# First loads with buffers of their own, and the bias table on GpSimd: the start of a hybrid decoder layer

### Which function is being tuned?

```python
def hybrid_mixer(x, w_in, f_bias, conv_w, w_out, rel_bias):
    proj = x @ w_in                      # 1024 x 1024 by 1024 x 3076
    ...                                  # split into q, k, v of three kinds, conv b, c, h, gates f
    out_a = stick_breaking_attention(sb_q, sb_k, sb_v)            # 4 heads of 64
    out_b = dilated_window_attention(dl_q, dl_k, dl_v, rel_bias)  # bias = rel_bias[t5_bucket(distance)]
    out_c = forgetting_attention(fx_q, fx_k, fx_v, log_f)
    out_d = short_gated_conv(cv_b, cv_c, cv_h, conv_w)
    return concatenate([out_a, out_b, out_c, out_d]) @ w_out

def reference(...):
    mix = hybrid_mixer(x, ...)
    x = layer_norm(DN_ALPHA * x + mix, ln1_g, ln1_b)
    ffn = (silu(x @ w_gate) * (x @ w_up)) @ w_down                # D_FF = 2816
    return layer_norm(DN_ALPHA * x + ffn, ln2_g, ln2_b)
```

### Which lines change?

The 15 loads of x and ks go into x_raw and ks_raw, which lie where k_parts, v_parts and pt_parts are used later, and wait for nothing; the ring of five starts with the weights after them. The bias table is built by GpSimd ahead of its other work, in blank_t and rest instead of probs. rel_bias and conv_w come transposed from the host. The other small loads come after the load of wq 1, and blank_t after the table's store. The low parts of ks 1 to 3 go from GpSimd to VectorE. The warm-up is 44 matmuls, not 26.

```diff
-WARM_START, WARM_LN = 26, 56
+WARM_START, WARM_LN = 44, 56
...
-        raw[n] = n % RAW_EARLY if n < first_late else (n - first_late) % (RAW_EARLY + RAW_LATE)
+    in_ring = [n for n, u in enumerate(units) if u[0] not in ("x", "ks")]
+    for n, u in enumerate(units):
+        if u[0] in ("x", "ks"):
+            raw[n] = RAW_EARLY + RAW_LATE + n
+        elif n < first_late:
+            raw[n] = in_ring.index(n) % RAW_EARLY
+        else:
+            raw[n] = (n - first_late) % (RAW_EARLY + RAW_LATE)
...
-    if u in (("ks", 0), ("wv", 0, 0)) or u[0] in ("x", "wd"):
+    if u == ("wv", 0, 0) or u[0] in ("ks", "x", "wd"):
         return "dve"
...
+        x_raw = sb(head_start, "x_raw", [P, KC, S])
+        ks_raw = sb(head_start, "ks_raw", [P, 4, HALF])
+        head_start.close()
         k_parts = sb(early, "k_parts", [P, 2, 2, S], F32R)
+        v_parts = sb(early, "v_parts", [P, ST, 2, 4, HD], F32R)
+        pt_parts = sb(early, "pt_parts", [P, 2, 4, 2, P], F32R)
...
         def raw_slot(n):
-            r = RAW[n]
+            r, u = RAW[n], UNITS[n]
+            if u[0] == "ks":
+                return ks_raw[:, u[1], :]
+            if u[0] == "x":
+                at = u[2] * HALF if u[2:] else 0
+                return x_raw[:, u[1], at:at + width(n)]
...
             def small_loads():
-                sp.dma_start(rel_t[:, :], rel_bias.rearrange("b h -> h b"), allow_slow_non_contiguous=True)\
-                  .then_inc(small_loaded, 16)
...
                     if n == 4:
+                        sp.dma_start(rel_t[:, :], rel_bias).then_inc(rel_loaded, 16)
+                    if UNITS[n] == ("wq", 1):
                         small_loads()
...
                 elif st == ("evac", "k", 0, 0):
                     sp.wait_ge(tab_ready, 1)
-                    sp.dma_start(tab_scr, probs[0:4, 1:3, :].rearrange("p a n -> p (a n)")[:, 0:TAB])\
+                    sp.dma_start(tab_scr, rest[0:4, :, :].rearrange("p a n -> p (a n)")[:, 0:TAB])\
                       .then_inc(tab_stored, 16)
+                    sp.dma_start(blank_t[:, :], bass.AP(blank.tensor, S, [[0, P], [1, S]]))\
+                      .then_inc(blank_loaded[0], 16)
...
+            base = blank_t[0:4, :]
+            tab = rest[0:4, :, :].rearrange("p a n -> p (a n)")[:, 0:TAB]
+            starts = bucket_starts() + [(None, S)]
+            exact = BUCKETS // 2
+            pool.memset(tab, MASKED).then_inc(tab_step, 1)
+            pool.wait_ge(rel_loaded, 16)
+            pool.tensor_scalar(base[:, 0:exact], rel_t[:, 0:exact], -1.0, None, ALU.mult).then_inc(tab_step, 1)
+            for n in range(exact, len(starts) - 1):
+                b, seg = starts[n][0], base[:, starts[n][1]:starts[n + 1][1]]
+                pool.tensor_scalar(seg, rel_t[:, b:b + 1].broadcast_to([4, starts[n + 1][1] - starts[n][1]]), -1.0,
+                                   None, ALU.mult).then_inc(tab_step, 1)
+            segments = len(starts) - 1 - exact + 2
+            pool.wait_ge(tab_step, segments)
+            pieces = ((0, 128, 1, 1), (0, 128, 4, 2), (0, 128, 16, 3),
+                      (132, 512, 4, 1), (144, 512, 16, 2), (528, 1008, 16, 1))
+            for n, (lo, hi, step, count) in enumerate(pieces):
+                op = pool.tensor_scalar(tab[:, lo + TAB - S:hi + 1 + TAB - S:step], base[:, lo:hi + 1:step],
+                                        -float(np.log(count)), None, ALU.add)
...
-            def bias_table(part):
...
-                for n in range(len(starts) - 1) if part < 3 else ():
-                    if n % 3 == part:
-                        b, seg = starts[n][0], base[:, starts[n][1]:starts[n + 1][1]]
-                        dve.scalar_tensor_tensor(out=seg, in0=seg, scalar=rel_t[:, b:b + 1], in1=seg,
-                                                 op0=ALU.subtract, op1=ALU.add).then_inc(tab_step, 1)
...
                     dve.tensor_tensor(lo, raw, hi.bitcast(F32), ALU.subtract).then_inc(lo_dve, 1)
-                    if UNITS[n][0] == "x" and 3 <= UNITS[n][1] < 7:
-                        bias_table(UNITS[n][1] - 3)
```

More of the change, by code:

```diff
@@ L265, in plan @@
         order += [("split", n) for n in split_at.get(at, [])]
-    raw, raw_prev, holder, ring = {}, {}, {}, 0
-    for n in range(len(units)):
-        raw[n] = n % RAW_EARLY if n < first_late else (n - first_late) % (RAW_EARLY + RAW_LATE)
+    raw, raw_prev, holder = {}, {}, {}
+    in_ring = [n for n, u in enumerate(units) if u[0] not in ("x", "ks")]
[6 more added lines that the diff above has]
+            raw[n] = (n - first_late) % (RAW_EARLY + RAW_LATE)
         raw_prev[n] = holder.get(raw[n])
@@ L279, in place_loads @@
                 return
-            if raw[n] >= RAW_EARLY + late_open:
+            if RAW_EARLY + late_open <= raw[n] < RAW_EARLY + RAW_LATE:
                 return
@@ L297 @@
 SCHEDULE, UNITS, INDEX, SLOT, FREED, RAW, RAW_PREV, DONE = plan()
+N_START = sum(u[0] in ("x", "ks") for u in UNITS)
 def lo_engine(n):
     u = UNITS[n]
-    if u in (("ks", 0), ("wv", 0, 0)) or u[0] in ("x", "wd"):
+    if u == ("wv", 0, 0) or u[0] in ("ks", "x", "wd"):
         return "dve"
@@ L343, in layer @@
     cum_scr = nc.dram_tensor("cum_scr", [4, S], F32, kind="Internal").ap()
-    persistent, early, late = ExitStack(), ExitStack(), ExitStack()
+    persistent, head_start, early, late = ExitStack(), ExitStack(), ExitStack(), ExitStack()
     with persistent:
@@ L377, in layer @@
         cum_t = sb(early, "cum_t", [GATES, S])
-        v_parts = sb(early, "v_parts", [P, ST, 2, 4, HD], F32R)
         probs = sb(early, "probs", [P, 4, S])
-        pt_parts = sb(early, "pt_parts", [P, 2, 4, 2, P], F32R)
         f_t = sb(early, "f_t", [P, ST, GATES])
@@ L399, in layer @@
         raw_late = sb(late, "raw_late", [P, RAW_LATE, D])
-        ln_rows = sb(late, "ln_rows", [P, 4, D])
-        y = sb(late, "y", [P, D])
         silu_t = sb(late, "silu_t", [P, 2, GW])
@@ L406, in layer @@
         ht_lo = sb(late, "ht_lo", [P, 2, GW], F32R)
+        sb(late, "under_v_parts", [P, 4, D])
+        ln_rows = sb(late, "ln_rows", [P, 4, D])
+        y = sb(late, "y", [P, D])
         stats = sb(late, "stats", [P, 2, 6])
@@ L413, in layer @@
         Z_BANK, PT_BANK, PV_BANK, Y_BANK, X1_BANK = 3, 5, 7, 3, 4
-        raw_loaded = [sem(f"raw_loaded{i}") for i in range(RAW_EARLY + RAW_LATE)]
+        raw_loaded = [sem(f"raw_loaded{i}") for i in range(RAW_EARLY + RAW_LATE + N_START)]
         hi_ready, lo_pool, lo_dve = sem("hi_ready"), sem("lo_pool"), sem("lo_dve")
-        small_loaded, consts_ready = sem("small_loaded"), sem("consts_ready")
+        small_loaded, rel_loaded, consts_ready = sem("small_loaded"), sem("rel_loaded"), sem("consts_ready")
         done = sem("done")
@@ L522, in small_loads @@
             def small_loads():
-                sp.dma_start(rel_t[:, :], rel_bias.rearrange("b h -> h b"), allow_slow_non_contiguous=True)\
-                  .then_inc(small_loaded, 16)
                 sp.dma_start(fb_t[:, :], bass.AP(f_bias.tensor, 0, [[0, P], [1, GATES]]))\
                   .then_inc(small_loaded, 16)
-                sp.dma_start(conv_wt[:, :, :], conv_w[0].rearrange("j (c p) -> p j c", p=P),
-                             allow_slow_non_contiguous=True).then_inc(small_loaded, 16)
+                sp.dma_start(conv_wt[:, :, :].rearrange("p j c -> p (j c)"), conv_w).then_inc(small_loaded, 16)
                 sp.dma_start(seen_t[:, :], seen).then_inc(small_loaded, 16)
@@ L538, in _ @@
                         sp.wait_ge(lo_sem(RAW_PREV[n]), lo_count(RAW_PREV[n]))
-                    elif RAW[n] >= RAW_EARLY:
+                    elif RAW_EARLY <= RAW[n] < RAW_EARLY + RAW_LATE:
                         sp.wait_ge(z_ready, LATE_OPENED_BY[RAW[n] - RAW_EARLY] + 1)
@@ L543, in _ @@
                     if n == 4:
+                        sp.dma_start(rel_t[:, :], rel_bias).then_inc(rel_loaded, 16)
+                    if UNITS[n] == ("wq", 1):
                         small_loads()
-                    if UNITS[n] == ("wv", 0, 1):
-                        sp.dma_start(blank_t[:, :], bass.AP(blank.tensor, S, [[0, P], [1, S]]))\
-                          .then_inc(blank_loaded[0], 16)
                 elif st == ("evac", "k", 0, 0):
                     sp.wait_ge(tab_ready, 1)
-                    sp.dma_start(tab_scr, probs[0:4, 1:3, :].rearrange("p a n -> p (a n)")[:, 0:TAB])\
+                    sp.dma_start(tab_scr, rest[0:4, :, :].rearrange("p a n -> p (a n)")[:, 0:TAB])\
                       .then_inc(tab_stored, 16)
+                    sp.dma_start(blank_t[:, :], bass.AP(blank.tensor, S, [[0, P], [1, S]]))\
+                      .then_inc(blank_loaded[0], 16)
                 elif what == "bias":
@@ L606, in _ @@
                                    channel_multiplier=1).then_inc(consts_ready, 1)
+            base = blank_t[0:4, :]
[16 more added lines that the diff above has]
+                                        -float(np.log(count)), None, ALU.add)
```

(14 more changed lines are left out.)

### Where does the old version spend its time?

One profiled execution on the slowest core, in us unless ns is written; L12 is line 12 of the kernel. 1 busy time (PEld: TensorE's weight loads), 2 busy tenths in 40 slices (PEclk: granted clock), 3 DMA queues, 4 the chain that ended last, 5 costly groups with the idle time before them and its releaser, 6 DMA issues.

```text
span 349.9 us, 5188 instructions; the slowest of 8 cores (343.7 to 349.9 us)
## 1 busy us (share of the span) xinstructions
PE 315.2 (90%) x1868; PEld 269.6 (77%) x1868; DVE 241.3 (69%) x337; ACT 192.5 (55%) x291; POOL 177.6 (51%) x82
## 2 busy tenths in 40 slices
PE   3976899998999699999999897887999899899991
PEld 3854799886798599988989896766888688688881
DVE  2499256656449752247577645758799999999866
ACT  4452276664861452546534435656787577777740
POOL 2246046272555469296520816935267677667600
PEclk9999699999999999999999999999999999999997
DMA  7887533012353050504410296999489999999901
GB/s 154 272 235 232 192 124 120 3 45 75 122 183 118 11 211 33 174 19 162 134 47 5 68 293 239 273 308 374 152 281 311 328 317 334 330 340 325 352 4 60
DMA packets 19678, 64.37 MB, mean 184 GB/s; under 512 B 3260, under 2 KB 3260, under 8 KB 19652
## 3 DMA queue, kind: packets, MB, share of 16 engines
q1 hardware_dynamic: 19652, 64.03, 56.4%
HBM read 63.46 MB, written 0.56 MB: 183 GB/s over the span
## 4 chain that ended last, share of the span: by engine, by line
PE 42%; DVE 21%; issue 14%; ACT 10%; DMA 6%; POOL 5%; SPq 0%; DVEq 0%; ACTq 0%; POOLq 0%
PE ps L1024 11%; PE ps L1026 11%; PE ps L1025 11%; DVE x_t L855 4%; DMA raw<-xt 3%; DMA raw_late<-w_gu 2%; ACT w_hi L650 2%; PE ps L1046 2%; PE ps L1179 2%; POOL x_t L615 2%; DVE k_parts L870 2%; ACT k_parts L664 2%; DVE probs L796 2%; DVE pt_parts L973 2%; DVE probs L804 1%
## 5 line engine op out<-in xcount | busy, mean ns | idle before, releaser
L615 POOL TENSOR_TENSOR w_lo<-raw,w_hi 128x1024 fp32r<-128x1024 f32 (+2 forms) x30 | 74.5, 2486 | 71.7 <-ACT w_hi L650 71.6
L855 DVE TENSOR_TENSOR x_t<-raw,x_t 128x1024 fp32r<-128x1024 f32 (+1 forms) x34 | 55.2, 1632 | 14.5 <-ACT x_t L650 14.5
L1024 PE MATMUL ps<-w_hi,x_t 128*128 128x256 f32 (+1 forms) x192 | 54.5, 284 | 0.5 <-DVE v_parts L892 0.5
L1026 PE MATMUL ps<-w_hi,x_t 128*128 128x256 f32 (+1 forms) x192 | 54.0, 281 | 0.0
L1025 PE MATMUL ps<-w_lo,x_t 128*128 128x256 f32 (+1 forms) x192 | 53.9, 281 | 0.0
L650 ACT ACTIVATE w_hi<-raw 128x1024 fp32r<-128x1024 f32 (+2 forms) x40 | 40.1, 1012 | 23.5 <-PE ps L1026 12.3
L1024 PE MATMUL ps<-x_t,w_hi 128*128 128x512 f32 x96 | 41.1, 429 | 9.1 <-DVE x_t L855 9.0
L650 ACT ACTIVATE x_t<-raw 128x1024 fp32r<-128x1024 f32 (+1 forms) x41 | 40.1, 993 | 13.7 <-DMA raw<-xt 8.3
L1026 PE MATMUL ps<-x_t,w_lo 128*128 128x512 f32 x96 | 39.1, 408 | 0.0
L1025 PE MATMUL ps<-x_t,w_hi 128*128 128x512 f32 x96 | 39.1, 407 | 0.0
L1024 PEld LDWEIGHTS ps<-w_hi,x_t 128*128 128x128 f32 x192 | 36.3, 189 | 0.8 <-DVE v_parts L892 0.7
(11 more groups left out here) (130 smaller groups left out, 729.2 us busy)
## 6 DMA issues: line engine op xcount, KB each, us to landing
raw<-w_gu SPq DMA_DIRECT2D x22, 512.0 KB, 8.4
raw_late<-w_gu SPq DMA_DIRECT2D x22, 512.0 KB, 8.4
raw<-w_feat SPq DMA_DIRECT2D x16, 512.0 KB, 3.6
raw<-w_down SPq DMA_DIRECT2D x14, 512.0 KB, 7.8
raw<-w_out SPq DMA_DIRECT2D x8, 512.0 KB, 4.5
raw_late<-w_down SPq DMA_DIRECT2D x8, 512.0 KB, 8.3
raw<-xt SPq DMA_DIRECT2D x5, 512.0 KB, 5.3
raw<-w_v SPq DMA_DIRECT2D x4, 512.0 KB, 3.4
```

The source lines that it names most:

```text
L615: pool.tensor_tensor(lo, raw, hi.bitcast(F32), ALU.subtract).then_inc(lo_pool, 1)
L855: dve.tensor_tensor(lo, raw, hi.bitcast(F32), ALU.subtract).then_inc(lo_dve, 1)
L1024: pe.matmul(dst, w[0], v[0], start=first, stop=False)
L1026: return pe.matmul(dst, w[1], v[0], start=False, stop=last)
```

### How fast was the old version?

| | |
|---|---|
| time, median of 3 runs | 353.6 us (352.68 to 357.39) |
| profiled execution's span, core 2 (the slowest) | 349.9 us |
| spans of the 8 cores | 343.7 to 349.9 us |
| cores 0, 2, 4, 6 | 349.6, 349.9, 349.5, 349.5 us |
| cores 1, 3, 5, 7 | 346.0, 343.7, 345.5, 343.8 us |
| busy: TensorE, VectorE, ScalarE, GpSimd | 90%, 69%, 55%, 51% |
| 0 to 8.2 us | TensorE busy 2.96 us, 26 warm-up matmuls |
| first product's matmuls | from 8.21 to about 41.7 us |

### What happened to the run time?

New time over old: 0.967, so faster.

| | before | after |
|---|---|---|
| time, median | 353.6 us | 342.5 us (342.24 to 342.76) |
| ratio, with its 95% interval | | 0.967 [0.963, 0.971] |
| profiled execution's span, core 2 (the slowest) | 349.9 us | 341.0 us |
| spans of the 8 cores | 343.7 to 349.9 us | 335.9 to 341.0 us |
| ScalarE begins the split behind the first product, 8 cores | 36.9 to 41.7 us, mean 39.1 | 30.0 to 30.6 us, mean 30.3 |

A forecast was written before the change was run, and what follows sets the result against it. The first product was taken to be bound by VectorE's late x splits; with TensorE setting the stage it ends 10 us earlier, warm-up's 1 us set against waiting and 1 us given back: 343.8 us from 353.6, range 340.5 to 348.5.

The forecast's parts named there:

- That VectorE holds TensorE in the first product: First product, k of kind 0: TensorE waits 9.0 us for VectorE's x splits, as the bias table lies between them.
- That moving the table sets it free: Start of the kernel: the table's four groups, 13.6 us together on VectorE, move to GpSimd, idle until the first wq split.
- That lifting the ring lets the transfers run: Loads of x and ks: without reuse gaps, 5.2 MB at about 290 GB/s in by some 20 us, last split some 23.
- The sum: First product: 96 matmuls at 0.244 us, 23.4 us from 8.2 on, end at 31.6 instead of 41.6: 10 us less.
- The warm-up at about 1 us: Start of the first product: the longer warm-up can save about 1 us of slow matmuls.
- About 1 us given back in the dense weight stream: Last third of the kernel, where the weight stream is dense: about 1 us of the gain is lost again.
- its three terms of about 1 us: Whole kernel: longer warm-up saves about 1 us; against it a little waiting and about 1 us lost in the last third.
- The other side: Start: twenty loads delay the first x chunk, slow GpSimd holds up wq split and VectorE; about 358 us, slower chance 0.03.

### Why was the prediction right, and which of its terms were off?

**The main cause.** Before, the last split of x, which the first product needs, began at 32.5 to 35.4 us, because the bias table lay between the splits on VectorE and partly stood still under GpSimd's splits of the next weights; after, it begins at 22.2 to 24.0 us and TensorE runs through. The first product ends at 30.6 instead of 41.7 us on the slowest core and 8.8 us earlier in the mean, and the kernel takes 342.5 instead of 353.6 us, ratio 0.967 [0.963, 0.971]. With the table back on VectorE and the buffers, loads and warm-up as changed, the kernel takes 354.5 us, so without the move of the table nothing is won. The forecast was 343.8 us.

**That VectorE holds TensorE in the first product: right.** TensorE's wait for the x splits fell from 9.0 to 0.6 us.

**That moving the table sets it free: right, but the weight of it lay elsewhere.** The prediction took the table's 13.6 us as VectorE's own work. Of the 5.4 us in its last six operations on core 2, 4.3 were standstill: two of them took 2.4 and 2.3 us where 0.2 is the undisturbed duration, and each ended 0.1 us after a GpSimd split did. Another 1.0 us lay in a group of ten before them (2.78 for 1.74 us). With one wait added to the kernel before, which keeps GpSimd's splits of wq until the table is done, the six take 1.33 us and the kernel 349.7 us: 3.9 of the 11 us without moving the table at all (ratio 0.986 [0.979, 0.993], so 2.5 to 7.6 us). With the buffers of their own but the table on VectorE, the kernel takes as long as before (354.5 us, ratio 0.999), because the earlier weights bring GpSimd's splits forward under ten other table operations, 6.1 us for 1.8; with that one wait in addition it takes 345.8 us, in a single run. So that standstill, and the half clock that follows it, eats about 8 us there. What is left, 3.3 us above the changed kernel, is the table's own operations and the 1.0 us of standstill that the wait does not take out; the runs do not part these two.

**That lifting the ring lets the transfers run: right, and worth more than the x chunks it was argued for.** The rate from 8.2 to 20.7 us is 331 GB/s where the prediction counted on 290, and the last split begins at 22.5 us on core 2 for a forecast of its end at 23. With the ring put back, and the table on GpSimd, the kernel takes 348.2 us: 5.7 us for the buffers. Part is TensorE waiting for late x splits, 2.0 to 2.9 us on three cores looked at, with five to eight matmuls at half clock behind such a wait on some; on three cores the loads of values' weights also come late: they reuse buffers of x chunks, the second lands at 35.3 us on the slowest core, and ScalarE's evacuation of k, which stands behind their splits, begins 0.8 to 1.6 us later for it. The prediction did not name these loads.

**The two parts need one another.** Buffers without the table moved: nothing (ratio 0.999). Table moved without the buffers: 5.4 us. Both: 11.1 us. (Either part alone was run with the longer warm-up and the small loads where the change has them. The low parts of ks 1 to 3 went back to GpSimd together with the table's return to VectorE; their own share was not measured.) The prediction's sum did not depend on this, since it set the end by TensorE's own 96 matmuls.

**The sum: right within about 1 us.** 96 matmuls at 0.244 us from 8.2 us on made 31.6 us. On core 2 they started at 7.1 us, came every 0.23 us or so with one wait of 0.6 us among them, and ended at 30.5, so their 23.4 us came out as forecast; ScalarE's next split, which waits for them, began at 30.6 us, and at 41.7 us before. The start at 8.2 us was that of one core in one execution: the eight cores started at 6.3 to 8.3 us before and at 6.6 to 7.9 after.

**The warm-up at about 1 us: mis-sized.** With 26 warm-up matmuls in the changed kernel it takes 345.5 us, 3 us more. On the core whose first product ended last, TensorE idled 2.8 us between the short warm-up and its first x chunk, and about twelve matmuls went at 0.43 in place of 0.23 us, 2.4 us. The mean over the eight cores is 1.2 us, near the forecast, but the slowest core of each execution sets the time. What makes up the 3 us beyond the 2.4 is not shown; that core's first chunk also came 1.3 us later than in the changed kernel's profile.

**About 1 us given back in the dense weight stream: not seen.** The eight cores' second layer norm begins 9.8 us earlier in the median, the first product's end 8.8 us in the mean. The spans are 8.9 us shorter in the mean. Single cores differ: core 2 was 11.1 us earlier at the end of its first product and has 8.9 us less span, core 0 was 9.6 us earlier and has 12.7 us less. The time fell by 11.1 us as a median over several executions, which one profile of each kernel does not account for to the microsecond. That the forecast came within 1.3 us of it is in part luck: it took the gain of one core for that of the kernel, and its three terms of about 1 us did not come out one by one.

**The other side,** that twenty loads at once delay the first chunk and slow table operations on GpSimd hold up wq, did not happen: the first product's matmuls start at 6.6 to 7.9 us on all cores (6.3 to 8.3 before), and the table is done 1.8 us before wq's split.

### What carries over to other kernels?

Before a group of small operations is costed by its mean, look at it by form and set the long ones beside what GpSimd does at that time: a VectorE operation of 0.2 us that takes 2.3 and ends with a GpSimd operation is standing still, and one wait that orders the two engines can bring a good part of what moving the work brings (3.9 of 11.1 us here). Loading earlier and clearing the queue of the engine behind it are one change: alone, the earlier loads here moved a collision and gained nothing. A ring of buffers is paid for where it frees last, and that can be the weights of the next step, and not the chunk one is looking at.

### What did the runs show of the hardware?

- A VectorE operation that meets a running GpSimd `tensor_tensor` with SBUF operands stands still until its end. Small ones ended 0.1 us after it: 2415 ns for 4x129 elements, 2284 ns for 4x96, where 0.2 us is the undisturbed duration. A split of 128x1024 ended 1.1 us after it, 3.37 us in place of 1.21. This held for `tensor_scalar`, and for `scalar_tensor_tensor` with both tensors in SBUF: ten took 6.1 us for 1.8 us undisturbed. The Trainium skill, page "SBUF — State Buffer", section "Who interferes with whom", names `tensor_scalar`, and any VectorE instruction with two SBUF inputs against a GpSimd instruction that reads SBUF; the runs agree, with these numbers.
- It works the other way too. GpSimd's split of 128x512 took 1.3 us at the least and 1.8 to 2.9 us in other places, and the one of 128x1024 took 2.4 us at the least and up to 3.5 us. On core 1 of the kernel before one began at 21.89 us and took 2.91 us, and VectorE's x split from 22.44 us on, inside it, kept its 1.20 us. So an overlap in the trace does not say by itself which of the two stands still; the durations do.
- Many small operations on GpSimd were dear beside VectorE's splits: 14 of them took 7.3 us, 237 ns for 4x6 elements and 1590 ns for 4x199, but 748 ns for 4x216, where VectorE had 0.2 to 0.4 us for each. How much of this is standstill under VectorE's splits is not parted here.
- TensorE's granted clock does not fall behind every wait of one length. In the kernel before, its last wait in the first product was 3.1 to 3.7 us on cores 0, 2, 4 and 6: on core 2 the 12 matmuls behind it went at half clock (1.2 GHz), 0.43 for 0.23 us each, on cores 4 and 6 the clock fell one to two us after work had begun again, and on core 0, after 3.58 us of waiting, it stayed at full. Cores 1 and 3, with waits of 1.0 and 1.4 us, kept it as well. With the ring put back, waits of 2.0 to 2.5 us on cores 0, 1 and 6 were followed by five to eight such slow matmuls, while core 2 of the kernel before kept full clock behind a wait of 2.2 us. So the cost of one standstill more, some 2 us, varies from its own length to twice that (an estimate from the 2.4 us that the 12 slow matmuls cost).
